# Mamba-2 mixing units: the carried state times C of the whole group, two heads per stationary, with the decay put on the result

## The diff under test

In place of C times each head's decay (GpSimd) and eight products with that, TensorE multiplies the carried state of two heads at a time (128 columns as stationary) with the plain C of the group, into PSUM bank 5, before the samples' product. VectorE multiplies the result with the decay in two halves of 64 partitions, adds it to `d_skip` times x (four operations), and after the state updates adds the diagonal part in one operation. The first two units of a layer, whose carried state is zero, leave the carried part out; for this they stand outside the loop. TensorE waits for VectorE to have taken the carried result before it overwrites bank 5.

```diff
--- before.py
+++ after.py
@@ -278,7 +278,8 @@
         win_out_a = view(xreg, 3072 + XBC * NB * 3, KT * NB * 2)
 
         E = view(xreg, 0, GH, CH)
-        Ce = view(xreg, 1024, GH, CH)
+        decay = view(xreg, 1024, GH, CH)
+        carried_y = decay.rearrange("p (j o) t -> p j o t", o=2)
         S = view(xreg, 2048, GROUPS, GH * HD)
         xdt = view(xreg, 3072, GH * HD)
         xe = view(xreg, 3584, GH * HD)
@@ -668,10 +669,6 @@
                         nc.gpsimd.tensor_copy(x_st[j], mix[:, (i % 2) * GT + j, bass.ds((i // 2) * CH, CH)])
                     nc.gpsimd.tensor_copy(B_st, mix[:, i % 2 + B0, bass.ds((i // 2) * CH, CH)]).then_inc(staged, 1)
 
-                    pool.wait_ge(smp_G, L + 1)
-                    pool.wait_ge(chunk_act, i * 2 + (1 + 2 * KT * L))
-                    nc.gpsimd.tensor_tensor(Ce, Ce, mix[:, i % 2 + C0, bass.ds((i // 2) * CH, CH)].unsqueeze(
-                        1).broadcast_to([P, GH, CH]), ALU.mult).then_inc(chunk_Ce, 1)
                     for g in range(GROUPS):
 
                         pool.wait_ge(seq_new, i * 2 + (g + 1 + 2 * NB * L))
@@ -904,7 +901,7 @@
                     hi(mB, 0, SLAB)
 
                     act.wait_ge(cum_in, i * 16 + (16 + 16 * KT * L))
-                    nc.scalar.activation(Ce, E, ACT.Exp).then_inc(chunk_act, 1)
+                    nc.scalar.activation(decay, E, ACT.Exp).then_inc(chunk_act, 1)
                     act.wait_ge(chunk_seg, i + (KT * L + 1))
                     nc.scalar.activation(E, E, ACT.Exp).then_inc(chunk_act, 1)
                     used(mA, 1)
@@ -1443,8 +1440,7 @@
                 st.step(v.tensor_copy(yd_s[:, 0:GT, :], ps[:, 5, 0:GT * NS].rearrange("p (k t) -> p k t", k=GT)))
                 link(v.tensor_copy(yd_s[:, GT:KT, :], ps[:, 7, 256:256 + GT * NS].rearrange("p (k t) -> p k t", k=GT)))
 
-                with dve.Fori(0, KT) as i:
-                    outer = st.enter(i, 7 + 7 + 2 + 2 + 3)
+                def mixed(i, carried):
                     c, h0 = i // 2, (i % 2) * GH
                     mA, mB = i * 2 + first["mix"], i * 2 + (first["mix"] + 1)
                     lo(mB, 0, SLAB)
@@ -1467,6 +1463,17 @@
 
                     dve.wait_ge(chunk_act, i * 2 + (2 + 2 * KT * L))
                     v.tensor_tensor(E, E, cbm.unsqueeze(1).broadcast_to([P, GH, CH]), ALU.mult).then_inc(chunk_G, 1)
+                    if carried:
+                        from_S = ps[:, 5, :].rearrange("p (j t) -> p j t", j=GT)
+                        st.step(v.tensor_tensor(carried_y[0:HD, :, 0, :], carried_y[0:HD, :, 0, :], from_S[0:HD], ALU.mult))
+                        link(v.tensor_tensor(carried_y[HD:P, :, 0, :], carried_y[HD:P, :, 1, :], from_S[HD:P], ALU.mult))
+                        for j in range(GT):
+                            y = mix[:, (i % 2) * GT + j, bass.ds(c * CH, CH)]
+                            ins = v.scalar_tensor_tensor(y, y, prm(L, "d_skip")[:, bass.ds((i % 2) * GT + j, 1)],
+                                                         carried_y[:, j, 0, :], ALU.mult, ALU.add)
+                            if j < GT - 1:
+                                st.step(ins)
+                        ins.then_inc(carried_taken, 1)
                     used(mA, 1)
 
                     dve.wait_ge(taken[0], mA + 2)
@@ -1493,15 +1500,26 @@
                     Sg = S[:, i % 2, :].rearrange("p (h d) -> p h d", h=GH)
                     link(v.tensor_tensor(Sg, Sg, over(dec[:, c, bass.ds(h0, GH)], HD), ALU.mult))
                     st.step(v.tensor_tensor(S[:, i % 2, :], S[:, i % 2, :], ps[:, 6, :], ALU.add))
-                    for j in range(GT):
-                        y = mix[:, (i % 2) * GT + j, bass.ds(c * CH, CH)]
-                        ins = v.scalar_tensor_tensor(y, y, prm(L, "d_skip")[:, bass.ds((i % 2) * GT + j, 1)],
-                                                     ps[:, 7, j * CH:(j + 1) * CH], ALU.mult, ALU.add)
-                        if j < GT - 1:
-                            st.step(ins)
+                    if carried:
+                        y_c = mix[:, bass.ds((i % 2) * GT, GT), bass.ds(c * CH, CH)]
+                        dve.wait_ge(carried_taken, i - GROUPS + ((KT - GROUPS) * L + 1))
+                        ins = v.tensor_tensor(y_c, y_c, ps[:, 7, :].rearrange("p (j t) -> p j t", j=GT), ALU.add)
+                    else:
+                        for j in range(GT):
+                            y = mix[:, (i % 2) * GT + j, bass.ds(c * CH, CH)]
+                            ins = v.scalar_tensor_tensor(y, y, prm(L, "d_skip")[:, bass.ds((i % 2) * GT + j, 1)],
+                                                         ps[:, 7, j * CH:(j + 1) * CH], ALU.mult, ALU.add)
+                            if j < GT - 1:
+                                st.step(ins)
                     ins.then_inc(units_free, 1)
                     lo(mB + 1, 1, SLAB)
-                st.leave(outer, KT)
+
+                for i in range(GROUPS):
+                    mixed(i, False)
+                with dve.Fori(GROUPS, KT) as i:
+                    outer = st.enter(i - GROUPS, 7 + 2 + 3 + 7 + 2 + 2)
+                    mixed(i, True)
+                st.leave(outer, KT - GROUPS)
 
                 dve.wait_ge(units_free, (KT + 1) * (L + 1))
                 v.tensor_tensor(yo_s[0:NGS].rearrange("p (h d) -> p h d", d=HD),
@@ -2071,7 +2089,7 @@
                                      E_s[g * NS:(g + 1) * NS, h, :], start=True, stop=True)
                     ins.then_inc(smp_y, 1)
 
-                def mix_unit(c, g, first_unit):
+                def mix_unit(c, g, first_unit, carried):
                     i = c * 2 + g
                     mA, mB = i * 2 + first["mix"], i * 2 + (first["mix"] + 1)
                     slab(mA, 0, KT, h_hi, h_lo)
@@ -2086,6 +2104,10 @@
                     mm(ps[:, 7, NST:2 * NST], B_st, mix[:, C0 + g, bass.ds(c * CH, CH)], start=True, stop=True)
                     if first_unit:
                         sample_y()
+                    if carried:
+                        for j in range(GT):
+                            mm(ps[:, 5, j * CH:(j + 1) * CH], S[:, g, j * P:(j + 1) * P],
+                               mix[:, C0 + g, bass.ds(c * CH, CH)], start=True, stop=True)
 
                     for gg in range(GROUPS):
                         pe.wait_ge(seq_in[gg], i * 16 + (16 + 16 * (NB + 1) * L))
@@ -2096,13 +2118,13 @@
                     slab(mB, 0, KT, h_hi, h_lo)
 
                     pe.wait_ge(chunk_G, i + (KT * L + 1))
-                    pe.wait_ge(chunk_Ce, i + (KT * L + 1))
                     for j in range(GT):
-                        for what in range(2):
-                            for odd in range(2):
-                                h, a = 2 * j + odd, HD * odd
-                                w, m = ((xdt[:, h * HD:(h + 1) * HD], E), (S[:, g, h * HD:(h + 1) * HD], Ce))[what]
-                                mm(ps[a:a + HD, 7, j * CH:(j + 1) * CH], w, m[:, h, :], start=(what == 0), stop=(what == 1))
+                        for odd in range(2):
+                            h, a = 2 * j + odd, HD * odd
+                            mm(ps[a:a + HD, 7, j * CH:(j + 1) * CH], xdt[:, h * HD:(h + 1) * HD], E[:, h, :], start=True,
+                               stop=True)
+                    if carried:
+                        pe.wait_ge(carried_taken, i - GROUPS + ((KT - GROUPS) * L + 1))
                     mm(ps[:, 6, :], Bt, xe, start=True, stop=True).then_inc(chunk_y, 1)
                     for gg in range(GROUPS):
                         ins = mm(ps[:, 4 + gg, :], Bm[gg * NS:(gg + 1) * NS], xe_s[gg * NS:(gg + 1) * NS], start=True, stop=True)
```

More of the change, by code:

```diff
@@ L407, in hybrid_decoder @@
         yo_ready, yo_turned = sem("yo_ready"), sem("yo_turned")
-        chunk_pe, chunk_seg, chunk_act, chunk_G, chunk_Ce = (sem("chunk_pe"), sem("chunk_seg"), sem("chunk_act"),
-                                                             sem("chunk_G"), sem("chunk_Ce"))
+        chunk_pe, chunk_seg, chunk_act, chunk_G, carried_taken = (sem("chunk_pe"), sem("chunk_seg"), sem("chunk_act"),
+                                                                  sem("chunk_G"), sem("carried_taken"))
         chunk_y, seq_pe, seq_new = sem("chunk_y"), sem("seq_pe"), sem("seq_new")
@@ L2112, in _ @@
                 for g in range(GROUPS):
-                    mix_unit(0, g, g == 0)
+                    mix_unit(0, g, g == 0, False)
                 with pe.Fori(1, NCH) as c:
                     for g in range(GROUPS):
-                        mix_unit(c, g, False)
+                        mix_unit(c, g, False, True)
                 pe.wait_ge(ya_ready, KT * (L + 1))
```

## The computation

```python
cum = jnp.cumsum(dt * a.astype(f32).reshape(G, HG), axis=2)
xdt = x * dt[..., None]
...
seg = cum[:, :, :, None] - cum[:, :, None, :]
decay = jnp.exp(jnp.where(causal, seg, -jnp.inf))
cb = jnp.einsum('bcqgn,bcsgn->bcqsg', cm, bm)
y_diag = jnp.einsum('bcqsgh,bcsghp->bcqghp', cb[..., None] * decay, xdt)
...
y_off = jnp.einsum('bcqgn,bcghpn->bcqghp', cm, s_prev) * jnp.exp(cum)[..., None]
y = (y_diag + y_off).reshape(bsz, nc * q, H, P)[:, :L]
...
y = y + d_skip.astype(jnp.float32)[:, None] * xs.astype(jnp.float32)
```

## Baseline

| what | value |
|---|---|
| median of 3 runs | 2057.47 us (2053.97 to 2065.43) |
| span of the profiled execution | 2057.9 us |
| TensorE busy (matmul) | 1927.6 us, 94% |
| VectorE busy | 1233.8 us, 60% |
| ScalarE busy | 846.2 us, 41% |
| GpSimd busy | 218.7 us, 11% |
| mean granted TensorE clock | 0.964 |
| share of the last chain on TensorE | 85% |

### Its profile

One profiled execution on the slowest core, in us unless ns is written; L12 is line 12 of the kernel. 1 busy time (PEld: TensorE's weight loads), 2 busy tenths in 40 slices (PEclk: granted clock), 3 DMA queues, 4 the chain that ended last, 5 costly groups with the idle time before them and its releaser, 6 DMA issues.

```text
span 2057.9 us, 36163 instructions
## 1 busy us (share of the span) xinstructions
PE 1927.6 (94%) x13204; PEld 1716.4 (83%) x13204; DVE 1233.8 (60%) x1783; ACT 846.2 (41%) x1030; POOL 218.7 (11%) x317
## 2 busy tenths in 40 slices
PE   4999999999999999987999999996599999999994
PEld 3888998997999999986889989995487878888884
DVE  3677667645523232336776666656565566888886
ACT  4332222454422122234322222635355456777774
POOL 3101211200000000001102212100100000000020
PEclk8999999999999999997999999997699999999997
DMA  9642443354234333325624333423547567999994
GB/s 337 236 165 93 133 133 108 128 210 150 96 132 142 104 134 132 118 76 201 241 92 140 127 101 129 151 82 125 186 144 264 194 204 249 362 385 383 382 385 171
DMA packets 146670, 376.99 MB, mean 183 GB/s; under 512 B 9712, under 2 KB 47024, under 8 KB 146080
## 3 DMA queue, kind: packets, MB, share of 16 engines
q1 hardware_dynamic: 119824, 274.61, 38.8%
q0 software_dynamic: 26768, 101.28, 13.6%
HBM read 340.06 MB, written 35.80 MB: 183 GB/s over the span
## 4 chain that ended last, share of the span: by engine, by line
PE 85%; DVE 4%; issue 4%; DMA 3%; ACT 2%; POOL 1%; DVEq 0%; POOLq 0%; ACTq 0%; SPq 0%
PE ps L1913 35%; PE ps L1921 17%; PE ps L2235 17%; PE ps L2256 4%; PE ps L1956 2%; PE ps L2105 1%; DMA adaw<-w_ada 1%; PE ps L1966 1%; PE ps L1935 1%; PE ps L2108 1%; PE ps L2106 1%; PE ps L2093 1%; DMA rawr<-w_gu 1%; PE ps L1988 1%; POOL wreg L737 0%
## 5 line engine op out<-in xcount | busy, mean ns | idle before, releaser
L1913 PE MATMUL ps<-h_hi,whi 128*128 128x272 f32 x2304 | 485.2, 292 | 7.1 <-DVE h_lo L1236 7.1
L1913 PE MATMUL ps<-h_lo,whi 128*128 128x272 f32 x2304 | 479.1, 289 | 0.0
L1913 PEld LDWEIGHTS ps<-h_hi,whi 128*128 128x128 f32 x2304 | 363.5, 189 | 49.8 <-issue 29.5
L1746 DVE TENSOR_TENSOR wlr<-rawr,whr 128x2048 fp32r<-128x2048 f32 (+1 forms) x162 | 322.1, 1993 | 121.3 <-ACT whr L1041 117.7
L1184 DVE TENSOR_TENSOR wlo<-raw,whi 128x1024 fp32r<-128x1024 f32 (+1 forms) x180 | 229.3, 1274 | 255.2 <-ACT whi L781 252.7
L1913 PEld LDWEIGHTS ps<-h_lo,whi 128*128 128x128 f32 x2304 | 363.5, 189 | 0.0
L781 ACT CAST whi<-raw 128x1024 fp32r<-128x1024 f32 (+1 forms) x180 | 193.7, 1076 | 347.5 <-PE ps L1921 342.1
L1041 ACT CAST whr<-rawr 128x2048 fp32r<-128x2048 f32 (+1 forms) x162 | 269.1, 1667 | 155.6 <-PE ps L2256 87.6
L1921 PE MATMUL ps<-h_hi,wlo 128*128 128x272 f32 x2304 | 311.7, 288 | 0.0
L1921 PEld LDWEIGHTS ps<-h_hi,wlo 128*128 128x128 f32 x2304 | 297.9, 188 | 0.0
L2235 PE MATMUL ps<-whr,hu_hi 128*128 128x512 f32 (+1 forms) x432 | 168.3, 390 | 7.0 <-DVE yu L1810 4.5
(11 more groups left out here) (411 smaller groups left out, 2683.2 us busy)
## 6 DMA issues: line engine op xcount, KB each, us to landing
rawr<-w_gu SPq DMA_DIRECT2D x90, 1024.0 KB, 9.7
adaw<-w_ada POOLq DMA_DIRECT2D x48, 1024.0 KB, 8.9
rawr<-w_dn SPq DMA_DIRECT2D x54, 768.0 KB, 9.5
raw<-w_mix SPq DMA_DIRECT2D x64, 512.0 KB, 3.4
raw<-w_gu SPq DMA_DIRECT2D x44, 512.0 KB, 3.3
raw<-w_out SPq DMA_DIRECT2D x32, 512.0 KB, 3.3
y_rows<-tables POOLq DMA_DIRECT2D x26, 512.0 KB, 2.9
raw<-w_xbc SPq DMA_DIRECT2D x24, 512.0 KB, 3.8
```

Of the source, the lines that this page charges most:

```text
L1746: v.tensor_tensor(ring_group(wlr, g).rearrange("p k s c -> p s k c"), raw_group(g), ring_group(whr, g).bitcast(F32).rearrange("p k s c -> ...
L1913: mm(ps[:, 2 * s + half, 0:HALF], whi[:, s, k * P:(k + 1) * P], a[:, k, half * HALF:(half + 1) * HALF], start=(n < 2), stop=False)
```

## Forecast, written ahead of the run

TensorE was taken to bound the kernel in the sixteen mixing units, busy throughout and waiting for nobody. 2057.5 - 3.8 (zero-state units) + 4 (waits) = 2057.7 us; predicted 2057 us, range 2048 to 2067.

## Measured

The kernel needs nearly the same time, 0.48% more.

| kernel | median | runs | ratio to before (95% interval) |
|---|---|---|---|
| before | 2056.39 us | 6 | |
| changed | 2068.01 us (2063.73 to 2070.39) | 6 | 1.0048 (1.0033 to 1.0062) |

The change makes the kernel about 10 us, half a per cent, slower. The profiled execution had a span of 2068.5 us against 2057.9 us.

What follows compares the result with a forecast made beforehand.

Steps and rivals of the forecast that it cites:

- VectorE's new work: Ahead of everything later in a unit: two 64x512 products from PSUM and four additions of 1.12 us, about 2.6 us.
- TensorE's new product: In twelve units, four full-width products come back as eight records of 0.12 us, 0.96 us a unit.
- TensorE's work: Mixing units: 0.95 us of half-width records goes, 0.96 returns in twelve; only four zero-state units save, 3.8 us.
- GpSimd's product is worth nothing: Mixing units: GpSimd's product goes, but TensorE did not wait for it, so no time is saved.
- the carried result is in time: VectorE has taken the carried result at about 289.8 us; TensorE needs that at 293.4.
- the waits for the copies of x and B: TensorE's transposes wait 0 to 0.9 us behind GpSimd's delayed copies, about 0.4 us over ten units, 4 us.
- a late unit gives the next one room: Ten units: waits differ because a late unit leaves the next one room; about 0.4 us each, not the full 0.9.
- the slack: Between the end of GpSimd's copies (275.61 us) and TensorE's transposes (277.31): 1.7 us, against 2.6 us of delay.
- The strongest way to a slower end: Later store and reload of states hold TensorE about 1.5 us in twelve units: 2072 us; slower by over 0.5%, 0.12.

## Afterwards

### Why the prediction was wrong

The main cause of the slowdown: VectorE's new work on the carried state, 3.14 us a unit, stands ahead of the update of the samples' states, and that update is one station of a ring that also holds the store of those states, the reload of the next ones, TensorE's product with them and the release of VectorE's next unit. From one carried unit's transposes to the next one's there are ten steps, five in each layer. The ring became longer than TensorE's own 30.29 us, by 1.47 us a step on average: the ten steps took 317.6 us, and 302.9 where TensorE waited nowhere. Two cuts of the ring, one at either end, show it: with the four additions moved behind the state updates the kernel took 2057.0 us, with the store left out 2051.7 us, against 2068.0. TensorE's new product is not the cause: with it in place and VectorE's part left out, the ten steps took 303.4 us, beside 303.2 before and 317.6 with the change.

**Right: TensorE's work.** The forecast was that half-width products overlap in pairs, so that eight of them for four full-width ones is an even trade and only the units with zero state save time, 3.8 us. Measured: 30.29 us for a carried unit's own work against 30.27, and 29.40 for a unit without, 3.5 us saved in four. The Trainium skill, in "TensorEngine Tiling (Array Packing)", Tiling Modes, lists the array of 128 rows by 64 columns as two tiles and says that different tiles can load weights and multiply in parallel; by that rule the trade is even, and the trace agrees: 0.06 us for a record of half width, 0.12 for one of full width.

**Right: GpSimd's product is worth nothing.** GpSimd's busy time fell from 218.7 to 172.1 us, and no wait of TensorE was for it.

**Right in kind: the carried result is in time, the states' traffic is not.** In the fifth unit TensorE needed the carried result at 294.4 us, and VectorE had taken it at 291.1 (289.77 + 1.35). That the delay would come back through GpSimd and the states was forecast too.

**Wrong, and the step that failed: the waits for the copies of x and B, put at 0 to 0.9 us, about 0.4 us on average over ten units, 4 us, on the ground that a late unit gives the next one room.** Measured: 14.7 us over ten steps, nearly 1.5 us in each, and none of the ten steps was shorter than 31.0 us. The ground was false. A unit's VectorE work is released by TensorE's samples' product, which stands behind the transposes. If TensorE comes late to the transposes, VectorE's next unit, its store and its reload are late by as much. A wait therefore gives no room to the next unit; it repeats in full. Without that ground the forecast's own 0.9 us (2.6 of delay for 1.7 of slack) would have come ten times, 9 us; the rest is size. In the kernel before this tie was hidden: VectorE began its unit 1.0 us after the samples' product had ended (280.35 for 279.34), as it was at work on the low part of a weight tile then. After, it begins 0.15 us after it.

**Mis-sized with it:** VectorE's new work was put at 2.6 us and measured 3.14: the first of the four additions waits 0.35 us for the products ahead of it, and the four took 1.35 us for 1.12. TensorE's new product was priced as work, but not as a delay of VectorE's release. For the step from the fifth to the sixth unit the sum closes. From the transposes to the states' update it was 19.8 us (277.31 to 297.13) and is now 23.4 (277.95 to 301.34), so +3.6. That is 3.14 of new work and 1.25 of later release (0.9 for the new product, the rest a wait for the reload), less the 0.87 by which VectorE's idle time behind the release shrank: 3.5. The new product's 0.9 us and that 0.87 cancel. From the update to the next transposes it takes 8.9 us (301.34 to 310.22). 23.4 + 8.9 = 32.3, which is that step's length; the same sum for before is 28.7, under the 30.3 that TensorE needs. The 1.6 us between is the slack, and it was read rightly; the delay set against it was 3.6, not 2.6.

**Overlooked: a second path, and a reload that became slower.** The other path goes from the states' update by the store and the reload to TensorE's product with the samples' states. Its lines from the fifth unit to the sixth, of before

```profile
297.13 1.28 DVE L1491 TENSOR_TENSOR wreg<-wreg,ps 128x512 f32<-128x512 f32 x2
...
303.03 1.20 POOL L682 DMA_DIRECT2D wreg<-s_ssm  x2 [3.23 <-DMA o_ss<-wreg]
...
304.95 0.33 SPq L510 DMA_DIRECT2D raw<-w_mix  x1
...
308.55 0.14 PEld L2093 LDWEIGHTS ps<-wreg,mix 128*32 128x32 f32 x4
```

and of the changed kernel, and then the times from issue to landing of all 32 reloads, before and changed:

```profile
305.94 6.26 SPq L511 DMA_DIRECT2D raw<-w_mix  x2
307.53 1.20 POOL L679 DMA_DIRECT2D wreg<-s_ssm  x2 [3.47 <-DMA o_ss<-wreg]
...
312.27 0.17 PEld L2115 LDWEIGHTS ps<-wreg,mix 128*32 128x32 f32 x4 [0.36 <-issue]
```

```profile
DMA to landing us min/median/max: 2.8/3.0/4.4
```

```profile
DMA to landing us min/median/max: 2.8/3.9/4.6
```

Before, the second of the two reloads was issued at about 303.7 and took 3.0 us, so it had landed 1.9 us before TensorE came to the product at 308.55. In the changed kernel it was issued at 308.19, took 3.98 us and landed at 312.17, just ahead of the product. So this path had 1.9 us of room, and the new product ahead gave it 0.9 more; against that stand the 3.6 us by which the states' update came later and another 1.3 from the update to the landing (9.5 us before, 10.8 now), 1.0 of it in the reload itself. It came 2.1 us late, level with the copies' 2.0. Before, the reload was issued ahead of SyncE's load of weights (304.95); now it comes behind one (305.94). So it is in all ten steps: before, the weight load came 0.7 to 2.7 us behind the reload, which took 2.9 to 3.2 us; in the changed kernel it came 0.7 to 2.3 us ahead, and the reload took 3.4 to 4.3. That the weight load is what slows the reload is read from these rows; no run here changed that alone.

This is why copying x and B earlier on GpSimd, which took away every wait that the profile had named for them, left the kernel at 2064.7 us: TensorE then waited 13.3 us for the reload in place of 10.2 us for the copies and 1.9 for the reload. What looked like the releaser was one of two paths of one ring.

**The strongest way to a slower end** was named rightly, the store and reload of the states holding TensorE by about 1.5 us in each carried unit. It was held for the unlikely case and priced over twelve units at 2072 us; it was 1.5 us over ten.

### What to carry to other kernels

Before work is put on an engine with slack, follow its output to where it comes back to that engine's own start. If the path closes (a buffer is stored, reloaded and used ahead of the next release), compare the whole round with the bound engine's step: where the round is the longer one, the wait does not average out, it comes in every step. A transfer that moves in time may meet another one: price it by where it will lie, not by where it lay. Put new work behind the last thing in the step that others wait for. And where a wait ends, look for what would have ended it next: here two paths ended within some tenths of a microsecond, and freeing the one that the profile named gained little.

### What was not expected of the hardware

GpSimd's product of 2.4 us had run beside VectorE's work and cost it almost nothing: with it gone, VectorE's subtraction in the same stretch (128x1024) took a median of 1.204 us for 1.213, with the longest at 1.209 for 1.271.

The store and the reload of the states took 3.75 and 3.98 us in the chain, each for 128 x 512 x 4 bytes = 262 KB. The Trainium skill, "DMA: Bandwidth & Descriptors", Anatomy of one DMA — SWDGE (gpsimd) path, puts one transfer on GpSimd's path at a fixed 2.0 us and the bytes at 436 KB a microsecond; an estimate by that page is 2.6 us. The measured ones are longer, the reloads of before too with a median of 3.0 us; two transfers run at a time here, beside the weight loads, and no run here parts the fixed share from the rest. So nearly 8 us of a round of 32 are two such transfers, one behind the other.
